# Expert weights: cast by GpSimd's DMA queue on the way into SBUF, in place of bf16 copies in DRAM

### What is the reference?

```python
D_MODEL, BATCH, SEQ, N_EXPERTS, EXPERT_FF = 1024, 16, 2048, 16, 1024   # cap = 2 * 2048 / 16 = 256
def reference(...):                                  # DEPTH = 1
    h = rms_norm(x, norm1_g[i])
    z = einsum("bsd,dk->bsk", h, w_in[i])            # 3584 columns: glu_a, glu_b, pool_in, two gates
    gates = sigmoid(z[..., c3:] + b_gate[i])
    y_conv = conformer_conv(...)                     # GLU, depthwise conv (31), LayerNorm, swish, Dc -> D
    y_pool = multiscale_pool(...)                    # centred means minus token, linear per group
    x = x + einsum("bsd,de->bse", gates[..., :D] * y_conv + gates[..., D:] * y_pool, w_out[i])
    x = x + expert_choice_ffn(rms_norm(x, norm2_g[i]), w_router[i], w_exp_gate[i], w_exp_up[i], w_exp_down[i])
    g = sigmoid(rms_norm(x, norm3_g[i]) @ w_ple_gate[i] + b_ple_gate[i])
    x = x + g * rms_norm(p[i] @ w_ple[i], ple_norm_g[i])
    return rms_norm(x, final_g)

def expert_choice_ffn(h, w_router, w_gate, w_up, w_down):     # weights: 16 x 1024 x 1024 each, fp32
    aff = softmax(einsum("bsd,de->bse", h, w_router), axis=-1)
    top_val, top_idx = top_k(swapaxes(aff, 1, 2), 256)        # each expert picks 256 tokens of a sequence
    xg = h[b, top_idx]
    hid = silu(einsum("becd,edf->becf", xg, w_gate)) * einsum("becd,edf->becf", xg, w_up)
    ye = einsum("becf,efd->becd", hid, w_down) * top_val[..., None]
    return scatter_add(ye, top_idx)
```

### What does the change do?

The bf16 copies in DRAM are gone. GpSimd's queue now loads each expert's matrices from fp32 in DRAM with the cast on the way, in 24 DMAs per expert (one for each 128 rows of a matrix, 256 KB written). Gate and up of the next expert are issued behind its gather and ahead of this expert's four scatters; down of the next expert is issued behind them. SyncE loads no expert weights any more.

```diff
@@ -89,7 +89,6 @@
     X1 = dram("x1_scr", [TOK, D], F32, "Internal")
     H2 = dram("h2_scr", [TOK, D], BF16, "Internal")
     ACC = dram("acc_scr", [TOK, D], F32, "Internal")
-    W16 = [dram("w16_%d" % m, [NE, D, D], BF16, "Internal") for m in range(3)]
     W32 = (w_eg, w_eu, w_ed)
 
     ARENA = 206 * K
@@ -203,7 +202,7 @@
     sem = {}
     for name in (
         "identf colpk identb wrl bplel g1l g2l wcol wpooll woutl wpgl wplel pgl fgl wa accz "
-        "xa0 xa1 xa2 xc0 xc1 xc2 xc3 x1st0 x1st1 h2st0 h2st1 cv0 cv1 cv2 cv3 "
+        "xa0 xa1 xa2 xc0 xc1 xc2 xc3 x1st0 x1st1 h2st0 h2st1 "
         "setup rowsq rowsd rowrs hb trA hTa hTd z v sgt ua ud zu vz pl "
         "dg cvp cb sq stp m2 vr rd ln tt ca "
         "gc yc gp gates sgc sgp m1 m2c mg wo x1a csq csd crs h2 tr2 h2T rt rmax sm ex aff "
@@ -255,21 +254,6 @@
                 e.wait_ge(C["h2"], t + 1)
                 e.dma_start(out=H2[rows, :], in_=h2t[t % 2][:]).then_inc(C["h2st%d" % (t % 2)], 16)
 
-
-        e.wait_ge(C["aff"], NTT)
-        e.wait_ge(C["rt"], NTT)
-        for j in range(2):
-            e.wait_ge(C["x1st%d" % j], 256)
-            e.wait_ge(C["h2st%d" % j], 256)
-        for c in range(4):
-            e.wait_ge(C["cv%d" % c], 12 * 32)
-        for x_ in range(NE):
-            sl = x_ % 2
-            if x_ >= 2:
-                e.wait_ge(C["dn"], 8 * (x_ - 1))
-            for m in range(3):
-                src = W16[m][x_].rearrange("(k p) f -> p k f", p=128)
-                e.dma_start(out=WE[sl][m][:], in_=src).then_inc(C["we%d" % (3 * sl + m)], 16)
 
 
         e.wait_ge(C["dn"], 8 * NE)
@@ -302,17 +286,6 @@
         e.dma_start(out=wr[:], in_=w_router.rearrange("(j p) e -> p j e", p=128)).then_inc(C["wrl"], 16)
         e.dma_start(out=bple_row[:], in_=b_ple).then_inc(C["bplel"], 16)
 
-        conv_pos = [0]
-
-        def copy_weights(n):
-
-            for c in range(conv_pos[0], conv_pos[0] + n):
-                x_, m = c // 3, c % 3
-                for hh in range(2):
-                    r = slice(hh * 512, (hh + 1) * 512)
-                    e.dma_start(out=W16[m][x_, r, :], in_=W32[m][x_, r, :], max_dma_last_dim=2048).then_inc(C["cv%d" % (c % 4)], 16)
-            conv_pos[0] += n
-
         for s in range(NSEQ):
             if s > 0:
                 e.wait_ge(C["gates"], 64 * s)
@@ -325,18 +298,9 @@
                     e.dma_start(out=Wpool[:, g, :], in_=w_pool[g, :, :]).then_inc(C["wpooll"], 16)
                 for k in range(8):
                     e.dma_start(out=Wout[:, k, :], in_=w_out[k * 128:(k + 1) * 128, :]).then_inc(C["woutl"], 16)
-            for b in range(NBLK):
-                e.wait_ge(C["ud"], 2 * (NBLK * s + b + 1))
-                copy_weights(2)
             e.wait_ge(C["zu"], 16 * (s + 1))
             for k in range(8):
                 e.dma_start(out=WA[:, k, :], in_=w_in[k * 128:(k + 1) * 128, 1536:3584]).then_inc(C["wa"], 16)
-            for b in range(NBLK):
-                e.wait_ge(C["cb"], 4 * (NBLK * s + b + 1))
-                copy_weights(2)
-            for b in range(NBLK):
-                e.wait_ge(C["mg"], 8 * (NBLK * s + b + 1))
-                copy_weights(2)
 
         def gather(x_):
             sl = x_ % 2
@@ -346,9 +310,22 @@
                 e.indirect_dma_start(out=xg[sl][:, q, :], out_offset=None, in_=H2,
                                      in_offset=bass.IndirectOffsetOnAxis(ap=col, axis=0)).then_inc(C["xg%d" % sl], 16)
 
+        def load_weights(x_, ms):
+
+            sl = x_ % 2
+            if x_ >= 2:
+                e.wait_ge(C["dn"], 8 * (x_ - 1))
+            for m in ms:
+                for k in range(8):
+                    e.dma_start(out=WE[sl][m][:, k, :], in_=W32[m][x_, k * 128:(k + 1) * 128, :]).then_inc(C["we%d" % (3 * sl + m)], 16)
+
+        e.wait_ge(C["aff"], NTT)
+        e.wait_ge(C["rt"], NTT)
+        for j in range(2):
+            e.wait_ge(C["x1st%d" % j], 256)
+            e.wait_ge(C["h2st%d" % j], 256)
+        load_weights(0, (0, 1, 2))
         e.wait_ge(C["idx"], 3)
-        for q in range(2):
-            e.wait_ge(C["h2st%d" % q], 256)
         gather(0)
         e.wait_ge(C["accz"], 128)
         for x_ in range(NE):
@@ -356,6 +333,7 @@
                 if x_ >= 1:
                     e.wait_ge(C["trg"], 4 * x_)
                 gather(x_ + 1)
+                load_weights(x_ + 1, (0, 1))
             for q in range(4):
                 s_, hh = q // 2, q % 2
                 n = 4 * x_ + q
@@ -369,6 +347,8 @@
                 col = idxT[:, hh, s_ * 16 + x_: s_ * 16 + x_ + 1]
                 e.indirect_dma_start(out=ACC, out_offset=bass.IndirectOffsetOnAxis(ap=col, axis=0),
                                      in_=ye[n % 2][:], in_offset=None, compute_op=ALU.add).then_inc(C["sc%d" % q], 16)
+            if x_ + 1 < NE:
+                load_weights(x_ + 1, (2,))
             if x_ == NE - 2:
                 for k in range(8):
                     e.dma_start(out=Wpg[:, k, :], in_=w_pg[k * 128:(k + 1) * 128, :]).then_inc(C["wpgl"], 16)
@@ -593,21 +573,21 @@
                 bk, free = ring.claim(C["sge"], n + 1)
                 e.wait_ge(*free)
                 if f == 0:
-                    e.wait_ge(C["we%d" % (3 * sl)], 16 * (x_ // 2 + 1))
+                    e.wait_ge(C["we%d" % (3 * sl)], 128 * (x_ // 2 + 1))
                 for k in range(8):
                     r = e.matmul(psf(bk), lhsT=Wg[:, k, fs], rhs=xgT[:, k, :], start=(k == 0), stop=(k == 7))
                 r.then_inc(C["hg"], 1)
                 bk, free = ring.claim(C["hid"], n + 1)
                 e.wait_ge(*free)
                 if f == 0:
-                    e.wait_ge(C["we%d" % (3 * sl + 1)], 16 * (x_ // 2 + 1))
+                    e.wait_ge(C["we%d" % (3 * sl + 1)], 128 * (x_ // 2 + 1))
                 for k in range(8):
                     r = e.matmul(psf(bk), lhsT=Wu[:, k, fs], rhs=xgT[:, k, :], start=(k == 0), stop=(k == 7))
                 r.then_inc(C["hu"], 1)
             if x_ + 1 < NE:
                 turn(x_ + 1)
             e.wait_ge(C["hid"], 8 * (x_ + 1))
-            e.wait_ge(C["we%d" % (3 * sl + 2)], 16 * (x_ // 2 + 1))
+            e.wait_ge(C["we%d" % (3 * sl + 2)], 128 * (x_ // 2 + 1))
             for q in range(4):
                 n = 4 * x_ + q
                 for h in range(2):
```

### Where does the old version spend its time?

One profiled execution on the slowest core, in us unless ns is written; L12 is line 12 of the kernel. 1 busy time (PEld: TensorE's weight loads), 2 busy tenths in 40 slices (PEclk: granted clock), 3 DMA queues, 4 the chain that ended last, 5 costly groups with the idle time before them and its releaser, 6 DMA issues.

```text
span 2929.9 us, 27903 instructions; the slowest of 8 cores (2855.5 to 2929.9 us)
## 1 busy us (share of the span) xinstructions
PE 1949.4 (67%) x9160; PEld 886.0 (30%) x9160; DVE 1236.1 (42%) x1556; ACT 803.1 (27%) x1271; POOL 379.2 (13%) x513
## 2 busy tenths in 40 slices
PE   3556868775553786777610049899898999467765
PEld 1222323332221332333300024444444444122221
DVE  2337644443234764333389942112111122145555
ACT  2221123443321112344300012121111121156564
POOL 2000000000000100000000012222121222123332
PEclk9778989998777898898855569999999999688787
DMA  8989997777699999999970016777676777756662
GB/s 165 134 98 127 106 110 143 141 130 115 135 117 172 127 127 116 151 149 146 142 203 0 0 29 161 205 175 208 166 194 187 190 203 164 152 124 151 155 160 75
DMA packets 211915, 406.52 MB, mean 139 GB/s; under 512 B 10816, under 2 KB 113984, under 8 KB 211520
## 3 DMA queue, kind: packets, MB, share of 16 engines
q0 software_dynamic: 128352, 188.57, 49.9%
q1 hardware_dynamic: 83424, 216.18, 25.0%
HBM read 450.65 MB, written 192.94 MB: 220 GB/s over the span
## 4 chain that ended last, share of the span: by engine, by line
PE 32%; DMA 25%; DVE 20%; issue 10%; ACT 8%; POOL 3%; DVEq 1%; ACTq 0%; SPq 0%; POOLq 0%
PE ps L407 11%; DMA acc_scr<-ye,idxT 10%; DMA xg<-h_scr,idxT 6%; PE ps L460 5%; DMA xtA<-x 3%; DMA x_scr<-x1t 3%; DVE ti L1102 3%; DVE affT L1104 3%; PE ps L617 3%; DVE tv L1100 3%; PE ps L635 2%; DMA h_scr<-h2t 2%; PE ps L580 2%; PE ps L514 2%; DMA WA<-w_in 1%
## 5 line engine op out<-in xcount | busy, mean ns | idle before, releaser
L407 PE MATMUL ps<-hT,WA 128*128 128x512 bf16 x1792 | 416.5, 390 | 69.2 <-DVE hT L980 48.3
L460 PE MATMUL ps<-vpad,dg 128*128 128x512 bf16 x992 | 236.1, 402 | 95.2 <-DVE dg L953 95.2
L407 PEld LDWEIGHTS ps<-hT,WA 128*128 128x128 bf16 x1792 | 178.5, 100 | 297.7 <-issue 101.8
L598 PE MATMUL ps<-xgT,we 128*128 128x512 bf16 x1024 | 246.4, 384 | 11.0 <-ACT ye L827 9.8
L605 PE MATMUL ps<-xgT,we 128*128 128x512 bf16 x1024 | 243.1, 380 | 0.0
L617 PE MATMUL ps<-we,hidT 128*128 128x512 bf16 x1024 | 230.8, 387 | 1.2 <-DVE hidT L1136 1.2
L1136 DVE TENSOR_TENSOR hidT<-ps,sge 128x512 bf16<-128x512 f32 x128 | 87.5, 691 | 262.6 <-PE ps L605 253.9
L635 PE MATMUL ps<-Wpg,h3T 128*128 128x512 bf16 x512 | 169.1, 490 | 38.0 <-DVE pT L1180 38.0
L370 POOL DMA_INDIRECT acc_scr<-ye,idxT x64 | 101.2, 1581 | 624.2 <-DVE ye L1149 323.2
L1149 DVE TENSOR_SCALAR ye<-ps,tvT 128x512 f32<-128x512 f32 x64 | 48.1, 751 | 295.9 <-DMA acc_scr<-ye,idxT 196.1
L460 PEld LDWEIGHTS ps<-vpad,dg 128*128 128x128 bf16 x992 | 100.3, 102 | 232.1 <-issue 128.4
(11 more groups left out here) (146 smaller groups left out, 2536.7 us busy)
## 6 DMA issues: line engine op xcount, KB each, us to landing
we<-w SPq DMA_DIRECT2D x48, 2048.0 KB, 30.2
w<-w_exp_gate POOLq DMA_DIRECT2D x32, 1024.0 KB, 46.0
w<-w_exp_up POOLq DMA_DIRECT2D x32, 1024.0 KB, 45.3
w<-w_exp_down POOLq DMA_DIRECT2D x32, 1024.0 KB, 48.2
xtA<-x SPq DMA_DIRECT2D x40, 512.0 KB, 13.2
x_scr<-x1t SPq DMA_DIRECT2D x32, 512.0 KB, 17.4
x<-x_scr SPq DMA_DIRECT2D x32, 512.0 KB, 4.7
x<-acc_scr POOLq DMA_DIRECT2D x32, 512.0 KB, 5.9
```

The source lines that it names most:

```text
L407: r = e.matmul(psf(bk), lhsT=W[:, k, c0:c0 + 128], rhs=hT[:, k, b * 512:(b + 1) * 512], start=(k == 0), stop=(k == 7))
L460: r = e.matmul(psf(bk), lhsT=dg[n % 2][:, k, :], rhs=vpad[:, i, b * 512 + k: b * 512 + k + 512], start=(k == 0), stop=(k == 30))
L598: r = e.matmul(psf(bk), lhsT=Wg[:, k, fs], rhs=xgT[:, k, :], start=(k == 0), stop=(k == 7))
```

### How long did it take before?

| | |
|---|---|
| Time, median of 3 runs | 2918.41 us (2904.48 to 3032.25) |
| Profiled execution | 2932.61 us, span of its slowest core 2929.9 us |
| Busy of that core | TensorE 67%, VectorE 42%, ScalarE 27%, GpSimd 13% |
| DMA queues, share of 16 engines | software (GpSimd's) 49.9%, 188.57 MB; hardware (SyncE's) 25.0%, 216.18 MB |
| HBM | read 450.65 MB, written 192.94 MB |

### Did it help?

Run time went up by 3.3%.

The changed kernel took 3042.81 us in the median of 4 runs (3005.12 to 3122.95). Against the kernel before, on the same chip, the ratio is 1.033, with a 95% interval of 1.022 to 1.044: slower. In some runs one half of the chip ran at a lower clock, and ratios and comparisons here use only the others: 3005.12 and 3009.15 us, beside 2904.48 and 2918.41 us before. The profiled execution took 3009.15 us, its slowest core 3007.5, beside 2929.9 before.

What follows compares the result with a forecast made beforehand. The DMA engines were expected to bound the expert stage, at 57 us of work per expert against TensorE's 50. The sum was 2918 - 170 + 240 = 2988, say 2985 us, range 2860 to 3110.

Steps and rivals of the forecast that it cites:

- two large terms: Whole kernel: 170 us saved in stages A to C by removing the copies, 240 us added in the expert stage.
- Cast cost: Expert stage: cast loads take 41 us of all engines per expert instead of 21; DMA work rises from 37 to 57.
- The opposite miss: Expert stage: a cast rate nearer that of the copies would put the kernel past 3100 us.
- The time per expert: Expert stage: 65 us per expert instead of 50, as DMA work won't overlap perfectly; 15 x 16 = 240 us added.
- the scatters behind 4 MB of weights and the two output buffers: Expert stage: scatters queue behind gate and up weights and only two output buffers exist, so overlap is imperfect; 65 us per expert.
- the delays that were named: Expert stage: scatters behind 4 MB of weights, only two output buffers, each scatter waiting for the one before.
- The saving ahead of the experts: Stages A to C: without the copies, 170 us saved of the 220 us that loads and stores hold in the chain.
- The pieces: Stages A to C: loads of x and stores of x1 and h2, 17 to 22 us each, shrink to a third or less.
- The rival: Experts take the bare 57 us (+110), A to C return all 220 us: near 2810 us; faster by over 2%: 0.17.

### Why the prediction came out right, and which terms were off

The prediction was 2985 us, slower; the ratio is 1.033 and the runs compared took 3005 and 3009 us. It was right by its mechanism, and near in its number partly by luck: its two large terms missed by some 60 us each, in opposite directions.

**The main cause.** The expert stage became bound by the DMA engines, since a cast load costs the engines by the fp32 bytes that it reads. Loading the 6.29 MB (as written) of one expert with next to nothing else under way took 40.3 us of all 16 engines with the cast, and 20.3 us without it. With gathers and scatters the engines were busy 91% of 61.9 us per expert, 56 us, more than the 50.5 us that an expert took before, when TensorE led. With the same loads in the same places of the same queue but without the cast (all experts using the bf16 copy of expert 0), the stage fell from 990 to 755 us and the whole kernel to 0.947 of before (0.940 to 0.954). That all experts shared one copy is not what did it: with the same copy loaded by SyncE's queue the stage took 808.5 us, as before the change. Together these two runs show the cause.

**Cast cost, forecast 41 us of all engines per expert, and 57 with gathers and scatters.** Right: 40.3 alone, about 56 in the stage. It was scaled from the loads at the kernel's start, which are cast too, 152 GB/s written; the expert weights alone ran at 156. The opposite miss that was named, a cast rate nearer that of the copies, did not come.

**The time per expert, forecast 65 us (+240).** Too high: 61.9 us, and +182 us over the stage (808 to 990). Eight us of idle engines per expert were allowed for the scatters behind 4 MB of weights and the two output buffers, and the real gap was 5 to 6; besides, the base was taken as 50 us per expert, set by TensorE, and was 50.5. Of these TensorE was busy 46 us (456.69 of 500 us), and most of the rest was its wait for gathered tokens. Of the delays that were named, the first scatter's was there (about 17 us to land instead of 6), but the later scatters landed sooner, and the median of all fell from 10.7 to 7.2 us. What held TensorE was the gather, which the prediction had not named: 11 us per expert, where it had been 4.5, and 4 us for the up weights. These waits overlap with the transfers that cause them. Issuing the gather ahead of the down weights removed its wait (it landed in 6.3 us instead of 14.7) and left the kernel at 1.036 of before (1.030 to 1.042): the wait went to the down weights, 9 us per expert, at an unchanged 91% of the engines. At the same DMA work, order could not buy more than the idle 9%, and this one bought nothing.

**The saving ahead of the experts, forecast 170 of the chain's 220 us.** This is the term most mis-sized: 108. The pieces shrank about as assumed or more (to a third or less was forecast; a load of x went from 13.2 to 4.6 us, a store of x1 from 17.4 to 2.6), but what the chain shows as DMA isn't all returned. The chain of the kernel before, shares of 733:960 (stage A, second sequence), then 1148:1476 (its stage C):

```profile
by line: PE ps L407 30.3%; DMA xtA<-x 26.4%; DVE tA L927 7.5%; issue 7.4%; DVE tB L927 5.0%; DVE dd L917 5.0%; ACT hb L665 4.1%; DVE hb L896 3.4%; PE ps L426 3.0%; DVE dg L953 1.9%; DVE upad L994 1.4%; DVE hT L980 1.3%; DVE dd L923 1.1%; AC
...
by line: PE ps L407 27.5%; DMA x_scr<-x1t 13.6%; issue 11.2%; DMA h_scr<-h2t 11.1%; PE ps L514 7.3%; PE ps L537 5.8%; ACT h2t L766 3.5%; DVE x1t L1077 2.0%; PE ps L519 1.8%; PE ps L554 1.6%; ACT L740 1.5%; DVE h2t L1081 1.3%; SPq L252 1.2%;
```
and of the changed kernel, the same stages, 694:881 and 1074:1368:

```profile
by line: PE ps L387 36.7%; issue 10.5%; DMA xtA<-x 9.8%; DVE tA L907 9.1%; DVE tB L907 6.1%; DVE dd L897 6.0%; ACT hb L645 4.9%; DVE hb L876 4.2%; PE ps L406 3.8%; DVE upad L974 1.8%; DVE hT L960 1.6%; DVE dd L903 1.4%; ACT upad L682 1.1%; 
...
by line: PE ps L387 30.3%; issue 20.2%; PE ps L517 7.6%; PE ps L494 7.4%; ACT h2t L746 5.9%; ACT L720 4.7%; DVE x1t L1057 4.0%; PE ps L499 1.9%; PE ps L534 1.9%; ACT ext L720 1.7%; ACT stC L748 1.6%; ACT L733 1.3%; DVE m2c L1042 1.0%; DVE s
```
In stage A the loads fall from 26.4% of 227 us (60) to 9.8% of 187 (18), 42 us less, and the stage is 40 us shorter: nearly all is returned. In stage C, the stores of x1 and h2 held 24.7% of 328 us, 81 us; they leave the chain, and the stage is only 34 us shorter. The first sequence's stage C shows it more sharply. Before, 428:733:

```profile
by line: PE ps L407 29.6%; issue 14.7%; DMA x_scr<-x1t 11.7%; PE ps L514 7.8%; PE ps L537 6.2%; ACT h2t L766 4.6%; DMA h_scr<-h2t 4.5%; DMA xtA<-x 3.4%; DVE x1t L1077 3.3%; ACT L740 3.1%; PE ps L519 1.9%; ACT L753 1.3%; ACT stC L768 1.2%; D
```
and after the change, 402:694:

```profile
by line: PE ps L387 30.7%; issue 20.2%; PE ps L517 8.2%; PE ps L494 8.0%; ACT h2t L746 6.0%; ACT L720 4.8%; DVE x1t L1057 4.0%; PE ps L499 2.1%; ACT ext L720 1.7%; ACT stC L748 1.6%; ACT L733 1.3%; DVE m2c L1042 1.0%; DVE stC L1020 1.0%; DV
```
Stores of x1 and h2 held 16.2% of 305 us, 49 us, and loads 10 more; without them the stage is 13 us shorter. In their place stand "issue" (45 us, now 59) and the small steps of each token tile: the square of the norm (4.6%, now 6.0%) and a line of ScalarE without a tile (ACT L740, now L720: 3.1%, now 4.8%). The latter is not the softmax itself but the load of ScalarE's table for its exponential, 1283 ns, ahead of 28 of the 32 tiles. The traces read as if a second chain, nearly as long, had run beside the stores all the time: norm, transpose, router and softmax of a tile. In both sequences together the 130 us of stores in the chain of stage C were worth 47. That this second chain had been that near is read from the traces; no run tried it by itself. The other 21 of the 108 us are the first sequence's stages A and B, which end 26 us earlier (402 instead of 428), less 5 us that the second's stage B takes longer.

**The rival.** A full queue at 57 us per expert with all 220 us returned would have ended near 2810. Both halves failed: the experts took 61.9 us, +182 us over the stage instead of +110, and 108 us were returned instead of 220. With the casts absent and the copies too, loads left to SyncE's queue, the kernel took 2827 and 2849 us beside 2931: the saving is real, 80 to 110 us, and the casts in the expert stage cost 182.

So 170 us of saving were forecast for 108, and 240 us of cost for 182: 62 and 58 us too many, in opposite directions, and their sum, +70, lay near the measured +78. That is luck: with the cost right and the saving still at 170, the sum would have been +12, no clear change of time.

### What carries over to other kernels?

Before moving a conversion from a copy in DRAM into the load itself, count the bytes that the load then reads, in the stage where it runs: here taking out the copies returned 108 us of the stages that held them, and the casts cost 182 us in the one stage that had a quarter of its DMA time left. Add up the engine time of all that a stage moves and compare it with the engine that leads; where the sum passed it here, another order of the queue did not help. And do not count a DMA's whole share of the chain as saved, here 130 us of stores returned 47: look for the chain beside it.

### What did the runs show of the hardware that was not expected?

With the same bf16 bytes and all loads on GpSimd's queue in pieces of 256 KB, the experts ran faster than with weights on SyncE's queue and gathers and scatters on GpSimd's: 755 us instead of 808.5, and 734 with pieces of 512 KB. A scatter landed in 7.1 us (median) instead of 11.2, TensorE waited 2.2 us per expert for the gathered tokens (24.1 us in 11 waits) instead of 3.6 (36.1 in 10), and its granted clock was 0.98 instead of 0.96 of 2.4 GHz in 1750:2250. One queue seems to spare the scatters the competition of a 2 MB load; that is an inference, since queue, piece size and place of issue changed together. It agrees with the reading that the changed kernel's loss is in the bytes that its casts read and not in its order. The Trainium skill, page "DMA: Bandwidth & Descriptors", section "Issuing engines are not separate DMA queues", says that DMAs of all issuers share the same 16 engines and interleave; that agrees with the longer landing of scatters beside another queue's loads here.

On GpSimd's queue bf16 rows of 2 KB went as packets of 4 KB (1536 for 6.29 MB), and a packet that reads 4 KB took 207 to 211 ns whether it wrote 4 KB or, cast, 2 KB; a packet of 2 KB on SyncE's queue took 99 ns.
